# Moving VectorE's normalisations, a weight split and two low parts inside a hand-written order

## The chip, the cores and the metric

The kernel runs on one core of a Trainium2 chip. The metric is the device time in microseconds (us) of one launch. A core has five engines with instruction queues of their own, each worked off in order: TensorE (PE, with its weight loads as PEld), VectorE (DVE), ScalarE (ACT), GpSimd (POOL) and SyncE (SP, which here issues DMAs). They meet at semaphores.

## The reference, cut to what matters

One step of a hybrid decoder for 512 prompt tokens and 8 x 4 sample tokens. One input projection (1024 wide input) gives the queries, keys, values, gates and the gMLP's u and v. Keys and values of prompt and cache pages are compressed (`gelu(blocks @ w1 + b1) @ w2 + b2`); attention runs over the compressed, the selected and the window's keys; v is normalised and mixed along the tokens; two projections and an output projection follow.

```python
kc = compress(jnp.concatenate([gather_pages(ck_cmp), k_cmp], axis=1), lw['cmp_k'])
vc = compress(jnp.concatenate([gather_pages(cv_cmp), v_cmp], axis=1), lw['cmp_v'])
...
v_n = layernorm(jax.nn.gelu(v), lw['v_norm_g'], lw['v_norm_b'])
sgu = jax.nn.gelu(u) * spatial_gate(v_n, lw['w_spatial'], lw['b_spatial'])
pb = (sgu * jax.nn.silu(zb)) @ lw['w_pb']
```

## The kernel before

Matmuls are made in three passes: each float32 operand is split into a high part (rounded to fp32r) and a low part (what the rounding left), and hi x hi, hi x lo and lo x hi are added in PSUM. Weights come in slots (B0, ..., V1, U0, U1, ZA0, ZA1, ZB0, ZB1, RA0, ...), each in two halves, through three raw buffers.

`plan()` writes out one list, `ORDER`, of small steps. Every engine walks this same list and issues what a step holds for it, so the list sets each engine's queue; an engine for which a step holds nothing passes over it. What steps do:

- `main` (L1727): the three-pass matmuls of one group into one of two PSUM banks; its bank must have been read by the evacuation of the group two before, and its slot's low parts must be made. `part` is a slice of such a group. For slots ZA and ZB, ScalarE makes a tanh of the bank (L1108) and VectorE evacuates it (L1406, or L1408 and L1410), at the place of the group in the list.
- `split` (ACT L1030) makes the high part of half a slot, `low` (DVE L1293) its low part; at each `low`, SP loads the half slot three later into the raw buffer.
- `ln2, i` (L1360, L1361): the second half of v's normalisation for token tile i, two VectorE instructions on 512 columns. For i = 0 five short ones go ahead.
- `sp, i`: TensorE multiplies the normalised tile i by the spatial weights (L1863) into one of two transposing banks, VectorE adds the bias and multiplies (L1375 to L1385).
- `xt, c, n`: TensorE transposes gathered rows of compression chunk c (L1873, or L1877 for chunks 0 and 5, which hold the prompt) into the same two banks; for most chunks ScalarE makes the high part (L1145) and VectorE the low part (L1448); for chunk 5 VectorE only copies (L1431). A transposing bank is used again when it has been evacuated.
- `hid` (L1888, chunks 0 and 5, plain float32, 32 matmuls of 62 columns), `hidh` and `hidl` (L1909 to L1912, the others): the compression's first product. A gelu on ScalarE (L1158) and `kc` (PE L1925 or L1930, DVE L1460 on) follow. Chunks 0 to 4 are keys, 5 to 9 values.
- `w1hi, 1` (ACT L1134) and `w1lo, 1` (DVE L1419): high and low part of the values' w1. `hid, 5` uses the raw w1; `hidh, 6` is the first to need the parts.
- `s_mask, q` (L1520 to L1532): VectorE adds the masks to the decode scores of batch half q and makes the maxima; `s_exp` (ACT L1167 to L1172), `s_scale` (DVE L1537 to L1542), then `s_pt` (PE L1976 to L1978 and, into the next transposing bank, L1971).
- `cs, 0`: TensorE's compressed prompt scores into a transposing bank, VectorE's mask (L1576) evacuates it.

The list around the change, as it stands before: `ln2 0, ln2 1, xt 5, hidl 4, sp 0, w1hi 1, hid 5, kc 4, w1lo 1, sp 1, main 37, low U1/1, ln2 2, ln2 3, xt 6 ...`, where main 37 is the third of U0's four groups; `low ZB0/0, split ZB0/1, s_mask 0, main 49, low ZB0/1, s_exp 0, s_scale 0, main 50, main 51, split ZB1/0, s_pt 0, ...`; and `low RA0/0, split RA0/1, s_mask 1, main 57, low RA0/1, s_exp 1, s_scale 1, main 58, cs 0, main 59, split RA1/0, s_pt 1, main 60`. Main 49 and 50 are ZA1's last two groups, main 51 is ZB0's first; main 57 and 58 are ZB1's last two, main 59 and 60 RA0's first two. A slash gives the half of the slot.

Of the kernel before, what the change touches and what calls it, by code (L numbers as in the profile page):

```python
# [28 lines left out]
NT = TP // P  # L29
# [27 lines left out]
SLOT = {s[0]: n for n, s in enumerate(SLOTS)}  # L57
# [113 lines left out]
def plan():  # L171
    order, groups = [], []
# [20 lines left out]
    def main(count):  # L193
        for _ in range(count):
            if state["n"] >= len(groups):
                return
            g = groups[state["n"]]
            order.append(g)
            state["n"] += 1
            if by_rows(g):  # L200
                continue
            if g[1] == SLOT["V1"] and g[2]:
                order.append(("ln", g[2] - 1))
                if g[2] == NT - 1:
                    order.extend([("ln", NT - 1), ("ln", NT), ("lnr",)])
            at = [x for x in groups if x[1] == g[1] and not by_rows(x)].index(g)
            if 2 <= g[1] < len(SLOTS) - 1:

                step = 2 if len(g) == 5 else 1
                if at in (step, 2 * step):  # L210
                    order.append(("low", g[1] + 1, at // step - 1))
                if at in (0, step):
                    order.append(("split", g[1] + 1, at // step))
# [32 lines left out]
    def take():  # L246

        n = len(order)
        main(1)
        group, after = order[n], order[n + 1:]  # L250
        del order[n:]
        return group, after

    u0 = [("main", SLOT["U0"], 1, hf) for hf in range(2)]
    u1 = [("main", SLOT["U1"], a, hf) for a in range(2) for hf in range(2)]
    extra = {3: [("ln", NT), ("lnr",)], 4: [("ln2", 0), ("ln2", 1)], 6: [("sp", 2), ("sp", 3), ("ln2", 4)],
             7: [("sp", 4), ("mix", u0[0]), ("mix", u0[1])], 8: [("mix", u1[0]), ("mix", u1[1])], 9: [("mix", u1[2])]}
    order += [("w1hi", 0), ("xt", 0, 0)]
    main(3)
# [1 line left out]
    for c in range(1, NCH):  # L261
        behind = [("hidl", c - 1)] if c - 1 in PAIRS else []
        if c == 5:
            order += [("xt", 5, 0)] + behind + [("sp", 0), ("w1hi", 1), ("hid", 5), ("kc", 4), ("w1lo", 1), ("sp", 1)]
            main(1)
            order += [("ln2", 2), ("ln2", 3)]
            continue
        order += [("xt", c, 0), ("xt", c, 1)] + behind
        if c == 1:
            main(1)  # L270
        if c == 8:
            order.append(u1[0])
        s, after = take()
        order += [("part", s, 0, 5), ("xt", c, 2), ("part", s, 5, 7), ("xt", c, 3), ("part", s, 7, 8), ("kc", c - 1), ("hidh", c)]
        order += ([s] if c != 7 else []) + [x for x in after if x not in (("ln", NT), ("lnr",))] + extra.get(c, [])
    order += [("hidl", NCH - 1)]

    def keys(q, first, count):
        order.extend(("kt", q, k) for k in range(first, first + count))
# [9 lines left out]
    for q in range(NQ):  # L289
        for n, step in enumerate(("s_max", "s_turn", "s_imp", "s_mask", "s_exp", "s_scale")):  # L290
            if step == "s_scale":
                continue
            order += [(step, q)]
            if q == 0 and n in (1, 2):
                keys(1, 3 * n - 3, 3)
            if step == "s_exp":
                order += [("s_scale", q)]
                main(1)
                if q == NQ - 1:
                    order += [("cs", 0)]  # L300
            main(1)
        order += [("s_pt", q)]
        if q == 0:
            keys(1, 6, 3)
        main(1)
        order += [("s_pv", q)]
        if q == 0:
            keys(1, 9, 3)
        order += [("o_row", q)]
        if q == 0:  # L310
            main(1)
            order += [("s_out", q), ("qkS", 1)]

    assert 59 <= state["n"] <= 61
    units = [(i, y, jh) for i in TILES for y in range(2) for jh in range(2)]
# [69 lines left out]


ORDER, UNITS = plan()
WIDE = [u for u, x in enumerate(UNITS) if x[0] > 1]

# [1716 lines left out]
```

How the kernel before makes its waits and increments, by code:

```python
        def wait_main_bank(eng, n):  # L674
            if n >= 2:
                e = main_by[n - 2]
                eng.wait_ge(main_act if e == "act" else main_dve, count(main_by, n - 1, e))
# [1 line left out]
        def wait_t_bank(eng, t):  # L680
            if t >= 2:
                e = T_USE[t - 2]
                eng.wait_ge(t_act if e == "act" else t_dve, count(T_USE, t - 1, e))
# [1 line left out]
        def wait_evacuated(eng, t):  # L685
            e = T_USE[t]
            eng.wait_ge(t_act if e == "act" else t_dve, count(T_USE, t + 1, e))
# [1 line left out]
        def wait_main_read(eng, s):  # L690
            n = MAIN_AT[s]
            e = main_by[n]
            eng.wait_ge(main_act if e == "act" else main_dve, count(main_by, n + 1, e))
# [1 line left out]
        def wait_tmp_read(eng, k):  # L696
            s = list(FN_AT)[k]
            if SLOTS[s[1]][0].startswith("ZA"):
                wait_main_read(eng, s)
            else:
                eng.wait_ge(mix_fn, mix_count(k))
# [39 lines left out]
        def wait_moved(eng, u):  # L742
            u = moves_with(u)
            eng.wait_ge(p_moved[u % 4], 16 * BY_SYNC * (u // 4 + 1))
            eng.wait_ge(p_moved_pool[u % 4], 16 * (16 - BY_SYNC) * (u // 4 + 1))
# [11 lines left out]
            def load_raw(r):  # L758
                s, hf = divmod(r, 2)
                if s >= len(SLOTS):
                    return
                name, kind, c0, w = SLOTS[s]
                if r >= NRAW:
                    sp.wait_ge(lo_done, r - NRAW + 1)
                    g = rows_of((r - NRAW) // 2)
                    if by_rows(g):
```

## Time and profile before

| | us |
|---|---|
| median of 3 runs (lowest, highest) | 572.04 (571.91, 572.24) |
| the profiled execution, its own time | 575.16 |
| its span, first to last instruction | 573.3 |
| TensorE busy in the span | 546.7 |
| VectorE busy in the span | 344.7 |

The mean granted TensorE clock over the span is 0.988 of full speed. The profiled execution took 3.12 us more than the median of the runs.

### The profile page before, as it was taken

How to read it: one execution, taken by the hardware profiler on the slowest of the kernel's cores; microseconds unless marked ns; L12 is line 12 of the kernel's file. 1: busy time of each engine (PE TensorE's matmuls, PEld its weight loads, DVE VectorE, ACT ScalarE, POOL GpSimd, SP SyncE). 2: the span in 40 equal slices, each digit the busy share in tenths (PEclk: the TensorE clock that was granted, in tenths of full speed). 3: DMA queues.
4: the chain of work that ended last, by engine and by line, in shares of the span. 5: the costliest groups of instructions: out<-in, count | busy, mean ns of one | idle time of the engine just before them, and what ended most of it. 6: DMA issues, size and time to landing. Idle time of an engine off the chain costs nothing.

```text
span 573.3 us, 12929 instructions
## 1 busy us (share of the span) xinstructions
PE 546.7 (95%) x5214; PEld 495.0 (86%) x5214; DVE 344.7 (60%) x854; ACT 257.1 (45%) x585; POOL 134.9 (24%) x237
## 2 busy tenths in 40 slices
PE   6899999999988989999999999999999999999994
PEld 4899999999977889989698877767788999999994
DVE  5633322488749657758555577776864377773465
ACT  5533434445513343224124278677775352223333
POOL 0016323122101140454400025657335000000000
PEclk9999999999979999999999999999999999999998
DMA  9436822646225352487733145756445624405103
GB/s 301 180 115 208 266 71 73 209 143 211 81 75 186 116 163 74 145 256 281 242 114 88 38 111 153 180 130 157 118 114 133 171 74 147 141 8 185 39 11 148
DMA packets 60238, 81.06 MB, mean 141 GB/s; under 512 B 7505, under 2 KB 48913, under 8 KB 59922
## 3 DMA queue, kind: packets, MB, share of 16 engines
q1 hardware_dynamic: 49088, 49.97, 28.6%
q0 software_dynamic: 10368, 29.14, 16.7%
q10 hardware_dynamic: 722, 1.12, 0.5%
q8 instruction: 42, 0.69, 0.5%
q14 instruction: 18, 0.15, 0.1%
HBM read 65.23 MB, written 8.13 MB: 128 GB/s over the span
## 4 chain that ended last, share of the span: by engine, by line
PE 61%; DVE 5%; ACT 1%; issue 1%; ACTq 0%; DVEq 0%
PE m L1727 40%; PE so L2035 4%; PE so L2042 3%; PE so L1948 2%; PE so L1909 1%; PE t L1873 1%; PE so L1910 1%; PE so L1912 1%; PE so L1996 1%; DVE w_lo L1293 1%; PE m L1811 1%; PE so L2022 1%; PE t L2015 1%; PE t L1971 1%; PE t L2008 1%
## 5 line engine op out<-in xcount | busy, mean ns | idle before, releaser
L1727 PE MATMUL m<-h_hi,w_hi 128*128 128x272 f32 x448 | 133.8, 299 | 1.7 <-DVE w_lo L1293 1.7
L1727 PE MATMUL m<-h_hi,w_lo 128*128 128x272 f32 x448 | 129.2, 288 | 0.0
L1727 PE MATMUL m<-h_lo,w_hi 128*128 128x272 f32 x448 | 128.8, 287 | 0.0
L1727 PE MATMUL m<-w_hi,h_hi 128*128 128x256 f32 (+2 forms) x360 | 104.4, 290 | 2.8 <-issue 1.9
L1727 PE MATMUL m<-w_lo,h_hi 128*128 128x256 f32 (+2 forms) x360 | 101.8, 283 | 0.0
L1727 PE MATMUL m<-w_hi,h_lo 128*128 128x256 f32 (+2 forms) x360 | 101.7, 282 | 0.0
L1293 DVE TENSOR_TENSOR w_lo<-raw,w_hi 128x1024 fp32r<-128x1024 f32 (+2 forms) x62 | 71.1, 1153 | 42.9 <-ACT w_hi L1030 42.9
L1727 PEld LDWEIGHTS m<-h_hi,w_hi 128*128 128x128 f32 x448 | 84.4, 188 | 13.1 <-issue 11.6
L1727 PEld LDWEIGHTS m<-h_lo,w_hi 128*128 128x128 f32 x448 | 84.5, 189 | 0.0
L1727 PEld LDWEIGHTS m<-h_hi,w_lo 128*128 128x128 f32 x448 | 84.4, 188 | 0.0
L986 POOL DMA_DIRECT2D U<-p_turn x108 | 58.2, 546 | 103.4 <-DVE p_turn L1633 102.2
L1727 PEld LDWEIGHTS m<-w_hi,h_hi 128*128 128x128 f32 (+1 forms) x360 | 67.6, 188 | 4.5 <-issue 2.1
L1727 PEld LDWEIGHTS m<-w_lo,h_hi 128*128 128x128 f32 (+1 forms) x360 | 67.9, 189 | 0.1
L1727 PEld LDWEIGHTS m<-w_hi,h_lo 128*128 128x128 f32 (+1 forms) x360 | 67.7, 188 | 0.1
L1030 ACT CAST w_hi<-raw 128x1024 fp32r<-128x1024 f32 (+2 forms) x62 | 61.0, 990 | 0.5 <-DMA raw<-in_w_in 0.4
L1145 ACT CAST xt_sb<-t 64x512 fp32r<-64x512 f32 x56 | 32.5, 580 | 40.0 <-PE t L1873 38.8
L1448 DVE TENSOR_TENSOR xt_sb<-t,xt_sb 64x512 fp32r<-64x512 f32 x64 | 44.1, 689 | 10.0 <-PE so L1912 5.2
L1609 DVE CUSTOM_DVE_ANT_0 U<-so,cst 128x512 f32<-128x512 f32 (+3 forms) x64 | 28.7, 484 | 20.1 <-PE so L2035 20.1
L1202 ACT ACTIVATE U<-U,st 128x512 f32<-128x512 f32 (+3 forms) x64 | 30.7, 551 | 18.3 <-DVE st L1622 18.3
L1727 PE MATMUL m<-x_hi,w_lo 128*128 128x272 f32 x128 | 36.9, 288 | 0.0
L1727 PE MATMUL m<-x_hi,w_hi 128*128 128x272 f32 x128 | 36.8, 287 | 0.0
L1727 PE MATMUL m<-x_lo,w_hi 128*128 128x272 f32 x128 | 36.8, 287 | 0.0
(306 smaller groups left out, 945.7 us busy)
## 6 DMA issues: line engine op xcount, KB each, us to landing
raw<-in_w_in SPq DMA_DIRECT2D x36, 512.0 KB, 4.2
U<-in_x_p SPq DMA_DIRECT2D x8, 512.0 KB, 5.3
raw<-in_w_o SPq DMA_DIRECT2D x8, 512.0 KB, 3.5
U<-p_turn POOLq DMA_DIRECT2D x54, 64.0 KB, 2.6
U<-p_turn SPq DMA_DIRECT2D x42, 64.0 KB, 2.8
raw<-in_w_in SPq DMA_DIRECT2D x8, 256.0 KB, 3.2
raw<-in_w_pa SPq DMA_DIRECT2D x8, 256.0 KB, 3.9
raw<-in_w_pb SPq DMA_DIRECT2D x4, 512.0 KB, 3.4
```

The lines of the kernel that those rows point to most:

```text
L986: pool.dma_start(*block_move(s[1], n)).then_inc(p_moved_pool[s[1] % 4], 16)
L1030: ins = nc.scalar.copy(hi, x)
L1145: ins = nc.scalar.copy(turned(xt_hi, r, g, b), TB[t % 2][64 * g:64 * g + 64, :].rearrange("p (q o n) -> p q o n", q=4, o=2))
L1202: ins = nc.scalar.activation(pb[u][:, j, 0:n], pb[u][:, j, 0:n], ACT.Copy, scale=st[:, m + 12 + j:m + 13 + j])
L1293: ins = v.tensor_tensor(lo, x, hi.bitcast(F32), ALU.subtract)
L1448: ins = v.tensor_tensor(turned(xt_lo, r, g, b), TB[(t + m - n) % 2][64 * g:64 * g + 64, :].rearrange("p (q o n) -> p q o n", q=4, o=2), tu ...
L1609: v.tensor_tensor_reduce(pb[u][:, a, 0:n], S[k % 3][:, 0:n], cs("causal")[:, 512 - n:512], 1.0, -3e38, ALU.add, ALU.max, st[:, m + a:m + a ...
L1727: ins = mm(out, lhs(a, k), rhs(b, k), start=(k == 0 and a + b == 0), stop=(k == n - 1 and a == 1))
L1811: ins = mm(out[32 * j:32 * j + 32, 0:64], x, raw[:, r % NRAW, k % 4, 64 * j:64 * j + 64], start=(k == 0), stop=(k == KD - 1), skip_group_c ...
L1948: mm(SO[32 * b:32 * b + 32, 512 * a + P:512 * a + 512], q_quarters[r, f, QB * q + b, :], keys[:, f, :, :], start=(f == 0), stop=(f == 3), ...
L2035: mm(S[k % 3][:, 0:n], qT[r, 2 * jh + jj, tok(i)], kT[r, y, 0:n], start=True, stop=True).then_inc(p_scored, 1)
L2042: ins = mm(O[64 * g:64 * g + 64, 256 * jh:256 * jh + 256].rearrange("p (j a r) -> p j a r", j=2, a=4), v_tok[:, y, k, g * DH:(g + 1) * DH] ...
```

## The change

`ln2 1`, `ln2 2` and `ln2 3` and the values' `w1lo 1` are put between `w1hi 1` and `hid 5`, behind `sp 0`. Since `hid` holds nothing for VectorE, they stand on VectorE between `sp 0` and `kc 4`. Before, `ln2 1` stood ahead of chunk 5's copies, `w1lo 1` behind `kc 4`, and `ln2 2` and `ln2 3` behind `low U1/1`. Further on, `low ZB0/1` and `low RA0/1` are taken from behind `main 49` and `main 57` to directly ahead of `s_mask 0` and `s_mask 1`. No operation is added, removed or resized.

```diff
-    extra = {3: [("ln", NT), ("lnr",)], 4: [("ln2", 0), ("ln2", 1)], 6: [("sp", 2), ("sp", 3), ("ln2", 4)],
+    extra = {3: [("ln", NT), ("lnr",)], 4: [("ln2", 0)], 6: [("sp", 2), ("sp", 3), ("ln2", 4)],
...
         if c == 5:
-            order += [("xt", 5, 0)] + behind + [("sp", 0), ("w1hi", 1), ("hid", 5), ("kc", 4), ("w1lo", 1), ("sp", 1)]
+            order += [("xt", 5, 0)] + behind + [("sp", 0), ("w1hi", 1), ("ln2", 1), ("w1lo", 1), ("ln2", 2), ("ln2", 3), ("hid", 5),
+                                                ("kc", 4), ("sp", 1)]
             main(1)
-            order += [("ln2", 2), ("ln2", 3)]
             continue
...
+    for q, name in enumerate(("ZB0", "RA0")):
+        order.remove(("low", SLOT[name], 1))
+        order.insert(order.index(("s_mask", q)), ("low", SLOT[name], 1))
```

## Rows read from the trace of the kernel before

**Rows 1.** The page: busy time of TensorE, and the group of `low`.

```profile
PE 546.7 (95%) x5214; PEld 495.0 (86%) x5214; DVE 344.7 (60%) x854; ACT 257.1 (45%) x585; POOL 134.9 (24%) x237
...
L1293 DVE TENSOR_TENSOR w_lo<-raw,w_hi 128x1024 fp32r<-128x1024 f32 (+2 forms) x62 | 71.1, 1153 | 42.9 <-ACT w_hi L1030 42.9
```

**Rows 2.** The timeline of TensorE around chunk 5: start, duration, line, operation, [idle before].

```profile
160.93 1.13 PE L1863 MATMUL t<-wsT,U 128*128 128x128 f32 x8 [0.71 <-DVE U L1361]
163.97 7.06 PE L1888 MATMUL so<-U,za 128*128 128x62 f32 x32 [1.92 <-issue]
...
173.73 0.41 PE L1727 MATMUL m<-h_hi,w_hi 128*128 128x272 f32 x1
```

**Rows 3.** The timeline of VectorE around chunk 5.

```profile
160.70 0.75 DVE L1360 SCALAR_TENSOR_TENSOR U<-U,st,prm 128x512 f32<-128x512 f32 x1
...
162.15 1.72 DVE L1431 COPY U<-t 64x256 f32<-64x256 f32 x4
...
164.69 0.29 DVE L1385 TENSOR_TENSOR sg<-sg,U 128x128 f32<-128x128 f32 x1
172.13 0.73 DVE L1460 SCALAR_TENSOR_TENSOR U<-so,prm,cst 128x126 f32<-128x126 f32 x2 [7.15 <-PE so L1925]
...
173.11 2.35 DVE L1419 TENSOR_TENSOR w_lo<-za,w_hi 128x1024 fp32r<-128x1024 f32 x2
...
180.40 2.81 DVE L1448 TENSOR_TENSOR xt_sb<-t,xt_sb 64x512 fp32r<-64x512 f32 x4
```

**Rows 4.** The timeline of TensorE at chunk 6's transposes.

```profile
176.87 1.03 PE L1873 MATMUL t<-cst,U 128*128 128x128 f32 x8
...
181.84 0.66 PE L1873 MATMUL t<-cst,U 128*128 128x128 f32 x4 [2.06 <-DVE xt_sb L1448]
```

**Rows 5.** The timeline of ScalarE from chunk 5 to chunk 6.

```profile
160.69 1.98 ACT L1134 CAST w_hi<-za 128x1024 fp32r<-128x1024 f32 x2
...
177.50 2.37 ACT L1145 CAST xt_sb<-t 64x512 fp32r<-64x512 f32 x4
```

**Rows 6.** Stretches: busy time of each engine, granted clock, DMA share, GB/s.

```profile
160.20:163.60 3.40, 1.15 (x9) 0.97 (x8) 3.32 (x7) 2.35 (x3) 0.00 (x0) 1.00 0.80 271
163.60:173.84 10.24, 9.87 (x49) 9.46 (x49) 2.95 (x8) 0.31 (x1) 0.00 (x0) 0.50 0.01 2
173.84:177.20 3.36, 3.36 (x30) 3.36 (x29) 3.33 (x6) 0.14 (x1) 0.00 (x0) 1.00 0.00 0
```

**Rows 7.** Line L1888: `hid 0` and `hid 5`, ns min/median/max, first and last start.

```profile
L1888 PE MATMUL so<-sg,U x32: 218/275/275, 106.6 to 110.0; 128*128 128x62 f32 x32
...
L1888 PE MATMUL so<-U,za x32: 421/421/445, 164.0 to 170.6; 128*128 128x62 f32 x32
```

**Rows 8.** The timeline of VectorE at the first decode mask.

```profile
263.05 0.43 DVE L1406 SCALAR_TENSOR_TENSOR za<-tmp,m 128x272 f32<-128x272 f32 x1
263.39 1.22 DVE L1293 TENSOR_TENSOR w_lo<-raw,w_hi 128x1024 fp32r<-128x1024 f32 x1
...
267.13 0.25 DVE L1542 TENSOR_SCALAR U<-U,gate_row 128x63 f32<-128x63 f32 x1
```

**Rows 9.** The timeline of TensorE behind the first decode mask.

```profile
264.75 0.36 PE L1727 MATMUL m<-h_hi,w_hi 128*128 128x272 f32 x1 [0.90 <-DVE w_lo L1293]
...
267.83 0.27 PE L1976 MATMUL t<-cst,U 128*32 128x128 f32 x1
```

**Rows 10.** The timeline of ScalarE behind the first decode mask.

```profile
263.17 1.18 ACT L1167 ACTIVATE U<-U,st 128x1056 f32<-128x1056 f32 x1 [1.89 <-DVE st L1532]
```

**Rows 11.** The timeline of VectorE behind the second decode mask.

```profile
301.40 0.43 DVE L1408 SCALAR_TENSOR_TENSOR tmp<-tmp,m 128x272 f32<-128x272 f32 x1
...
306.47 0.41 DVE L1576 TENSOR_TENSOR U<-t,cst 128x248 f32<-128x248 f32 x1
```

**Rows 12.** The timeline of TensorE behind the second decode mask.

```profile
303.59 0.36 PE L1727 MATMUL m<-h_hi,w_hi 128*128 128x272 f32 x1 [0.81 <-DVE w_lo L1293]
...
307.01 0.60 PE L1971 MATMUL t<-cst,U 128*128 128x128 f32 x4
```

## The prediction

> **What bounds the kernel now.** The page comes first: TensorE is busy for 546.7 of 573.3 us, VectorE for 344.7 [rows 1]. A VectorE change can pay only where TensorE stands idle or runs slowly, so next I read TensorE's timeline for idle time, and where the edits lie there are five places. Ahead of `sp 0` it is idle for 0.71 us and ahead of `hid 5` for 1.92 [rows 2]; between chunk 6's transposes for 2.06, released by VectorE's low part [rows 4]; behind the two decode masks for 0.90 and 0.81, both put down to `low` [rows 9, 12]. Then VectorE's timeline beside it: it idles for 7.15 us while `hid 5` runs, and has a queue of work on both sides of that hole [rows 3]. Last the stretches: right behind the gaps of 0.71 and 1.92 the granted clock is 0.50 from 163.6 to 173.8, which is 1.2 of 2.4 GHz, though TensorE is busy for 9.87 of those 10.24 us [rows 6]. `hid 5` pays most of it: 32 matmuls in 7.06 us, where `hid 0`, of the same shape, went from first to last start in 3.4 at full clock [rows 2, 7].
>
> The sums below are made in the profiled execution, which took 575.16 us with a span of 573.3. That is 3.1 above the median, 572.04, and I carry differences over to the median as they are.
>
> **First edit, the start of `hid 5`.** It waits for chunk 5's copies on VectorE, which began at 162.15, took 1.72 and ended at 163.87; TensorE began 0.10 later [rows 2, 3]. The row says only "issue" for this wait; I take the copies, because of that 0.10. `ln2 1` ran right ahead of them, from 160.70, and leaves: 162.15 - 160.70 = 1.45. The copies end at 162.42 and `hid 5` begins at 162.52. TensorE's idle time there goes from 0.71 + 1.92 = 2.63 to 1.18; the 0.71, a wait for `ln2 0`, stays.
>
> **The hole's new load.** VectorE's share of `sp 0` ended at 164.98, 1.11 behind the copies [rows 3]; now at 163.53. Behind it stand three `ln2` of 1.45 and `w1lo` of 2.35 [rows 3]: 6.70 in all, to 170.23. `w1lo` doesn't wait, since ScalarE's high part ended at 160.69 + 1.98 = 162.67 [rows 5]. What is queued behind: `kc 4`, which VectorE got at 172.13, 1.10 after the end of `hid 5` at 171.03 [rows 2, 3]. If `hid 5` ends before 169.1, `kc 4` and the rest of `sp 1` wait for the hole's load. TensorE meets that only at chunk 6's second transposes, which need `sp 1`'s bank. The edit issues no other DMA: SP does nothing in `ln2` or `w1lo`, and the store that POOL makes behind `ln2 4` keeps its place.
>
> **The clock in between.** No row shows the new pattern. Bounds: the clock falls at 163.6 and returns at 173.8 as before, or never falls. With the fall kept, 1.08 us of `hid 5` (162.52 to 163.60) run at full clock and do what takes 2.16 at half; 7.06 - 2.16 = 4.90 remain, so it ends at 168.50 instead of 171.03. From its end to main 37 were 2.70, all at half clock: main 37 begins at 171.20. It took 176.87 - 173.73 = 3.14 at full clock [rows 2, 4]; until 173.84 it gets 1.32 of that done, and ends at 173.84 + 1.82 = 175.66, which is 1.21 earlier. Of the 1.45, then, 0.24 goes back.
>
> **Chunk 6.** From its first transposes to the third were 181.84 - 176.87 = 4.97, because VectorE, behind `low`, `ln2 2` and `ln2 3`, came to the low parts only at 180.40 [rows 3, 4]. With both `ln2` gone VectorE is ready at 170.23 + 0.98 (`kc 4`, 172.13 to 173.11) + 1.11 (`sp 1`) + 1.15 (`low`) = 173.47, ahead of the transposes, and ScalarE is late next: its casts began 0.63 behind the transposes and four took 2.37 [rows 4, 5]. Two casts, 1.19, free VectorE for the first bank, 1.41 (half of 2.81), and 0.05 pass to TensorE: 3.28. That saves 1.69.
>
> First edit with the fall kept: 1.21 + 1.69 = 2.9 saved. With no fall on either side I rebuild before: `hid 5` ends at 163.97 + 3.5 = 167.5, `kc 4` follows at 168.5, and VectorE's queue of 0.98, 2.35, 1.11, 1.15 and 2.90 ends at 177.0; the first bank is free at 178.4. After, 173.47 + 1.41 = 174.9. That is 3.5. I take 3.2, halfway.
>
> **Second edit.** On its face it takes away 0.90 and 0.81. But main 51 needs two things: `low ZB0/1`, and the bank that VectorE's evacuation of main 49 frees (L1406 at 263.05). Before, the order was mask, evacuation, `low`; `low` ended at 264.61 and TensorE began at 264.75 [rows 8, 9]. After, it is `low`, mask, evacuation: the same three on one engine, so the evacuation ends where `low` ended. Saved: nothing.
>
> What is later is the mask, by one `low`: 1.15 [rows 1]. ScalarE's exponentials wait for it and begin at 264.32 instead of 263.17 [rows 10]; `s_scale` ended at 267.38 [rows 8] and now at 268.53. `s_pt` on TensorE began at 267.83 behind main 51 [rows 9], so 0.45 of the delay is covered by main 51, and it begins at 268.6: 0.75 lost.
>
> At the second mask main 59 gains a little, since the evacuation of main 57 needs just its first instruction (301.40, 0.43 long [rows 11]) to free the bank, now at 302.98, and TensorE could begin near 303.1 instead of 303.59 [rows 12]. But `s_pt`'s second transposes reuse the bank that `cs 0`'s mask evacuates on VectorE, behind `s_scale`: that ended at 306.88 [rows 11], now at 308.03, and TensorE, which began them at 307.01 [rows 12], begins at 308.1. Lost: 1.05, the gain at main 59 included. Together 1.8. Behind both places TensorE runs on without such a gap, so nothing gives it back. Bounds: 0 if main 51 and 59 cover all of it, and a gain of 1.7 if `low` alone was what TensorE waited for; I take 1.8, as the bank waits follow from the list. SP's loads of the two half slots start some 3 us earlier and pass no other DMA in the list; POOL does nothing in these steps.
>
> **Sum.** 3.2 - 1.8 = 1.4 saved: 572.04 - 1.4 = 570.6. Own range of this case: 2.9 - 1.8 = 1.1 to 3.5 - 1.8 = 1.7, so 570.3 to 570.9.
>
> **Rivals.**
> The clock falls before but not after, or returns earlier. For: idle time ahead of `hid 5` more than halves, and `hid 0`, behind a full stretch, kept its clock [rows 7]. Against: `hid 5` kept TensorE busy without a gap and the clock stayed at half [rows 6], so work of this kind doesn't bring it back. If it is back at main 37, that ends at 171.20 + 3.14 = 174.34, 2.53 earlier, plus 1.69: 4.2. With no fall VectorE sets the pace: 181.84 - 174.9 = 6.9. Less 1.8: 2.4 to 5.1 saved, 569.6 to 566.9. The Trainium skill (TensorE: Matmul & The Clock Gate, Why this matters for your kernels) advises against idle gaps between bursts of matmuls, as they return TensorE to half rate; by that rule the shorter gap would spare the fall and the time would be this rival's lower end, while the busy stretch at half clock shows that gaps are not the whole of it here.
>
> The moved low parts were the wait. For: the profile names L1293 as releaser at both places [rows 9, 12]. Against: the evacuation ahead of it, moved behind. 3.2 + 0 to 3.2 + 1.7 saved: 568.8 to 567.1.
>
> `hid 5` didn't wait for the copies. For: the row says "issue" [rows 2]. Then 1.69 of chunk 6 stands against 1.8: 572.1, no change.
>
> Slower: the clock falls after the change where in the runs it did not before. For: the profiled execution stands 3.1 above the median, and without the fall its chunk 6 would come 181.84 - 178.4 = 3.4 earlier, so the runs may not have the fall; `hid 5` now stands next to `sp 0`, both short of work for TensorE. Against: less idle time. Price: 181.84 - 2.9 = 178.9 after against 178.4 before, 0.5 lost, plus 1.8: 574.3. It decides as soon as the fall lasts through `hid 5`.
>
> **How the numbers follow.** The forecast 0.50, the spared clock 0.28, the low parts as the wait 0.09, no wait for the copies 0.06, the new fall 0.07. The prediction is the first one's 570.6. The range goes down to the spared clock's 566.9 and up to 571.5, the forecast with 0.6 for what the two terms may be off; it leaves out the last two and some edge, under 2 in 10. A measurement here can tell about 0.2% (1.1 us) from no change, that is below 570.9 or above 573.2. The forecast lies at that bound: 0.32 of its 0.50 count as faster, 0.18 as the same. Faster: 0.32 + 0.28 + 0.09 = 0.69; same: 0.18 + 0.05 = 0.23; slower: 0.07 + 0.01 = 0.08.
>
> **What would show it.** `hid 5` some 1.45 earlier right behind the copies; VectorE's hole of 7.15 gone; chunk 6's third transposes 3.3 behind the first, with ScalarE's casts ahead of them; the granted clock between 163 and 174; the gap ahead of main 51 as long as before, now released by L1406; `s_pt` beginning behind an idle TensorE, and L1971 at the second mask released by L1576. Wrong would be: no gap ahead of main 51, the clock whole, or `hid 5` where it was.

## The result, and the profile after

The changed kernel takes 567.25 us (566.59 to 567.56, 4 runs) against 572.14 before: a ratio of 0.9905, 95% interval 0.9881 to 0.9929. (The ratios of this document weigh every run and not the medians alone, so they can differ from the ratio of the medians by some 0.001.) That is 4.9 us faster where 1.4 was forecast. The time lies in the range given, but the gain is three and a half times the forecast one. It lies within the price of a rival, the spared clock (2.4 to 5.1 us).

The page of the kernel after, its first row of busy time and the row of the granted clock:

```profile
PE 541.5 (96%) x5214; PEld 490.5 (87%) x5214; DVE 345.1 (61%) x854; ACT 257.4 (46%) x585; POOL 135.0 (24%) x237
...
PEclk9999999999999999999999999999999999999998
```

TensorE does the same 5214 matmuls in 541.5 us of busy time instead of 546.7 [rows 1] (545.0 in a second trace of before, below): not less waiting alone, but the same work in less busy time. The timeline of TensorE around chunks 5 and 6 after the change, answering to [rows 2, 4] (lines stand 4 further down than before):

```profile
161.16 1.13 PE L1867 MATMUL t<-wsT,U 128*128 128x128 f32 x8 [0.72 <-DVE U L1365]
162.75 3.75 PE L1892 MATMUL so<-U,za 128*128 128x62 f32 x32 [0.46 <-issue]
...
167.94 0.37 PE L1731 MATMUL m<-h_hi,w_hi 128*128 128x272 f32 x1
...
171.03 0.60 PE L1877 MATMUL t<-cst,U 128*128 128x128 f32 x4
172.63 0.66 PE L1877 MATMUL t<-cst,U 128*128 128x128 f32 x4 [0.99 <-DVE sg L1389]
...
175.06 0.66 PE L1877 MATMUL t<-cst,U 128*128 128x128 f32 x4
```

`hid 5` takes 3.75 us instead of 7.06, and main 37 begins at 167.94 instead of 173.73. A new wait of 0.99 stands between chunk 6's first and second transposes, released by `sp 1` on VectorE (L1389). The stretches of the same place, columns as in [rows 6]:

```profile
160.40:163.80 3.40, 2.22 (x19) 2.05 (x18) 3.29 (x9) 2.35 (x3) 0.00 (x0) 1.00 0.84 276
163.80:174.00 10.20, 9.21 (x80) 8.74 (x79) 9.86 (x16) 2.54 (x6) 0.44 (x1) 1.00 0.00 0
```

The clock doesn't fall here. In the stretch ahead of 163.8, TensorE is busy for 2.22 us, where it was 1.15 [rows 6]. VectorE is now busy for 9.86 of 10.20 us. Its timeline, answering to [rows 3]:

```profile
160.93 1.72 DVE L1435 COPY U<-t 64x256 f32<-64x256 f32 x4
...
165.13 2.35 DVE L1423 TENSOR_TENSOR w_lo<-za,w_hi 128x1024 fp32r<-128x1024 f32 x2
...
170.30 0.73 DVE L1464 SCALAR_TENSOR_TENSOR U<-so,prm,cst 128x126 f32<-128x126 f32 x2
...
173.63 2.80 DVE L1452 TENSOR_TENSOR xt_sb<-t,xt_sb 64x512 fp32r<-64x512 f32 x4
```

The hole of 7.15 us is gone; `kc 4` (L1464) follows the moved work without idle time of its own, and chunk 6's low parts begin at 173.63 instead of 180.40. At the decode masks, TensorE first, then VectorE, then ScalarE (answering to [rows 8 to 12]):

```profile
256.61 0.39 PE L1731 MATMUL m<-h_hi,w_hi 128*128 128x272 f32 x1 [0.54 <-DVE za L1410]
...
260.61 0.27 PE L1980 MATMUL t<-cst,U 128*32 128x128 f32 x1 [0.72 <-DVE U L1546]
...
293.89 0.40 PE L1731 MATMUL m<-h_hi,w_hi 128*128 128x272 f32 x1 [0.25 <-DVE tmp L1412]
...
297.89 0.27 PE L1980 MATMUL t<-cst,U 128*32 128x128 f32 x1 [0.72 <-DVE U L1546]
...
298.95 0.33 PE L1975 MATMUL t<-cst,U 128*128 128x128 f32 x1 [0.57 <-DVE U L1580]
```

```profile
250.87 2.35 DVE L1297 TENSOR_TENSOR w_lo<-raw,w_hi 128x1024 fp32r<-128x1024 f32 x2
...
256.12 0.43 DVE L1410 SCALAR_TENSOR_TENSOR za<-tmp,m 128x272 f32<-128x272 f32 x1
...
298.48 0.41 DVE L1580 TENSOR_TENSOR U<-t,cst 128x248 f32<-128x248 f32 x1
```

```profile
256.25 1.18 ACT L1171 ACTIVATE U<-U,st 128x1056 f32<-128x1056 f32 x1 [2.75 <-DVE st L1536]
```

Both low parts of ZB0 now stand together, ScalarE waits 2.75 us for the mask where it waited 1.89 [rows 10], the evacuation of main 49 (L1410) has become what main 51 waits for (0.54 us, where a second trace of before has 0.62), and `s_pt` has idle time ahead of it that it did not have: 0.72 at both masks, and 0.57 more for the bank of `cs 0`.

### The profile page after: what moved, and what is told of

Its sections match the earlier page's. It is cut to its first block, busy times and chain, and to the rows that moved or that the text cites. A ratio compares the mean times of both kernels' runs of the same rounds, so it can differ in the third digit from the quotient of the medians.

```text
span 565.3 us, 12929 instructions
## 1 busy us (share of the span) xinstructions
PE 541.5 (96%) x5214; PEld 490.5 (87%) x5214; DVE 345.1 (61%) x854; ACT 257.4 (46%) x585; POOL 135.0 (24%) x237
## 4 chain that ended last, share of the span: by engine, by line
PE 82%; DVE 10%; issue 4%; ACT 2%; DMA 1%; ACTq 0%; DVEq 0%
PE m L1731 55%; PE so L2039 4%; PE so L2046 3%; PE so L1913 3%; PE so L1914 2%; PE so L1916 2%; PE t L1877 2%; PE m L1815 2%; PE so L1952 1%; DVE w_lo L1297 1%; PE so L2000 1%; DVE xt_sb L1452 1%; PE t L1757 1%; PE so L2026 1%; PE t L2019 1%
```

## The experiments

Medians in us, with the ratio to the kernel before and its 95% interval; the runs of the kernel before that they stand beside have medians of 572.08 to 572.19. Line numbers in the rows below shift by a few lines from kernel to kernel.

| run | median | ratio (interval) |
|---|---|---|
| before_again | 571.89 | 0.9991 (0.9976, 1.0007) |
| first_only | 565.31 | 0.9876 (0.9856, 0.9896) |
| second_only | 573.97 | 1.0043 (1.0026, 1.0060) |
| one_norm | 567.82 | 0.9934 (0.9912, 0.9956) |
| other_three | 571.43 | 0.9988 (0.9972, 1.0004) |
| filled | 571.81 | 0.9989 (0.9975, 1.0003) |
| late_hid | 573.00 | 1.0008 (0.9993, 1.0023) |
| first_lows | 564.14 | 0.9849 (0.9826, 0.9871) |
| filled_wide | 570.58 | 0.9969 (0.9956, 0.9981) |
| after_again | 567.61 | 0.9914 (0.9895, 0.9932) |
| first_only_again | 565.86 | 0.9901 (0.9876, 0.9925) |
| first_lows_again | 564.80 | 0.9876 (0.9854, 0.9898) |

The theory is that the forecast missed the clock: the idle time ahead of `hid 5` brings it down before the change, and moving `ln2 1` away spares it. It has three rivals: `hid 5`'s own matmuls of few columns bring the clock down; or the gain is VectorE's shorter queues; or the second edit pays.

**before_again.** No edit.

> The kernel before, unchanged, profiled once more. If the clock's fall at chunk 5 belongs to the kernel, it stands here too: the granted clock 0.50 for some 10 us from about 163.6, hid 5 in about 7.06 us. If it was one execution's accident, hid 5 takes about 3.7 us and the clock stays whole. The two other places where the first trace of before lost time against the trace of after, 1.3 us ahead of chunk 8's hidh (212.4 to 213.8) and 1.8 us in the second decode scores (280 to 286), should be gone if they were accidents, since the first trace stood 3.1 us above its median.

The stretch of the fall (columns as in [rows 6]), then `hid 5` and chunk 6's first and third transposes on TensorE's timeline:

```profile
163.93:174.17 10.24, 9.97 (x49) 9.56 (x50) 2.96 (x8) 0.31 (x1) 0.00 (x0) 0.50 0.01 2
```

```profile
164.20 7.06 PE L1888 MATMUL so<-U,za 128*128 128x62 f32 x32 [1.91 <-issue]
...
177.15 1.03 PE L1873 MATMUL t<-cst,U 128*128 128x128 f32 x8
...
182.07 0.66 PE L1873 MATMUL t<-cst,U 128*128 128x128 f32 x4 [2.00 <-DVE xt_sb L1448]
```

The fall belongs to the kernel: it is in both traces, and no run of before beside the experiments has a mean clock above 0.991, where the changed kernel's four have 0.995 to 0.997. The two other losses of the first trace are gone: matmul by matmul, this trace is 1.3 us ahead at chunk 8's `hidh` and 1.8 more in the second decode scores, 3.1 in all, and its span is 570.1. So what stood above the median in the first trace was not this fall. The second trace serves as before from here on.

**first_only and second_only.** The two edits apart; each is the diff above without the other half.

> Only the first edit (three normalisations and w1lo moved); the two low parts stay behind main 49 and main 57. If the second edit costs what the prediction said (0.75 and 1.05 us), this is 1.7 us below the changed kernel, about 565.5. If the moved low parts were what TensorE waited for, it is up to 1.7 above it, about 568.9. If they are hidden, it is the same, 567.2.

> Only the second edit (the two low parts ahead of the masks) on the kernel before. By the prediction's step 1.7 us slower, about 573.9, with the waits ahead of main 51 and 59 not shorter by more than 0.5 and new idle time ahead of s_pt. By the rival (the low parts were the wait) about 570.4.

The first edit alone gives 565.31, the second alone costs 1.9 us. Second_only's TensorE shows why, at `s_pt` of both masks:

```profile
267.13 0.27 PE L1980 MATMUL t<-cst,U 128*32 128x128 f32 x1 [0.72 <-DVE U L1546]
...
305.45 0.66 PE L1975 MATMUL t<-cst,U 128*128 128x128 f32 x4 [0.57 <-DVE U L1580]
```

The start-up, the first 25 us or so, differs a little from trace to trace, here by 0.22. With that taken out, second_only's matmuls stand 0.81 later than before_again's from the first of these on; then 0.56 is won ahead of main 59, and 0.91 and 0.72 are lost at the second mask: 1.9 in all. The prediction's 1.8 stands; the rival that the low parts were the wait falls.

**one_norm.** `ln2 1` alone is moved.

```diff
-    ... 4: [("ln2", 0), ("ln2", 1)], ...
+    ... 4: [("ln2", 0)], ...
-    ... ("sp", 0), ("w1hi", 1), ("hid", 5), ("kc", 4), ...
+    ... ("sp", 0), ("w1hi", 1), ("ln2", 1), ("hid", 5), ("kc", 4), ...
```

> Only ln2 1 moved, from ahead of chunk 5's copies to behind sp 0; w1lo, ln2 2, ln2 3 and the low parts stay where they were before. If the shorter idle time spares the clock, hid 5 takes 3.7 us at full clock, VectorE's old queue behind it (kc 4, w1lo, sp 1, low, ln2 2 and 3) sets chunk 6's third transposes at about 177.3, and it is some 4.7 us faster, 567.4. If the clock is not what counts and the earlier start alone does, 1.2 to 1.5 us, 570.8.

```profile
163.53 3.75 PE L1888 MATMUL so<-U,za 128*128 128x62 f32 x32 [0.46 <-issue]
...
177.64 0.66 PE L1873 MATMUL t<-cst,U 128*128 128x128 f32 x4 [2.78 <-DVE xt_sb L1448]
```

One VectorE step of 1.45 us, moved, is worth 4.3 us (572.08 - 567.82). `hid 5` runs at full clock; chunk 6's third transposes wait 2.78 for VectorE's old queue and still come 4.44 earlier than in before_again.

**other_three.** The first edit without that piece.

```diff
-    ... ("sp", 0), ("w1hi", 1), ("hid", 5), ("kc", 4), ("w1lo", 1), ("sp", 1)]
+    ... ("sp", 0), ("w1hi", 1), ("w1lo", 1), ("ln2", 2), ("ln2", 3), ("hid", 5), ("kc", 4), ("sp", 1)]
-            order += [("ln2", 2), ("ln2", 3)]
```

> The first edit without its first piece: w1lo, ln2 2 and ln2 3 go into the hole, ln2 1 stays ahead of chunk 5's copies, the low parts stay. If the clock falls because of the idle time ahead of hid 5, it falls here as before, and only chunk 6's shorter wait is saved: 1.7 us, about 570.4. If the shorter queues on VectorE are the gain and the clock is not, most of the first edit's gain stands, about 566 to 568.

```profile
166.14 7.06 PE L1887 MATMUL so<-U,za 128*128 128x62 f32 x32 [1.91 <-issue]
...
180.39 1.03 PE L1872 MATMUL t<-cst,U 128*128 128x128 f32 x8
...
183.78 0.66 PE L1872 MATMUL t<-cst,U 128*128 128x128 f32 x4 [0.45 <-DVE xt_sb L1447]
```

```profile
165.36:179.01 13.65, 12.87 (x62) 12.46 (x63) 9.98 (x18) 0.31 (x1) 0.00 (x0) 0.50 0.00 1
```

The clock falls as before, and the gain is 0.8 us, not distinct from none. Chunk 6 itself gained as forecast (third transposes 3.39 behind the first, 4.92 in before_again), but the fall lasted 13.65 here and main 37, at half clock for longer, gave 1.3 of it back. Shorter VectorE queues without the clock are worth little.

**late_hid.** The first edit, with idle time of TensorE put back ahead of `hid 5`: it is made to wait for `ln2 1` too, for 3.02 us, where it waits 1.91 in before_again.

```diff
+                    if c == 5:
+                        pe.wait_ge(vn_ready, 2)
                     wait_evacuated(pe, T_AT[("xt", c, 0)])
```

> The first edit alone, with hid 5 made to wait for ln2 1 as well, which ends some 2.6 us after the copies; the low parts stay. VectorE's order is that of the first edit, only TensorE's idle time is back, longer than before. If the idle time brings the clock down, it falls, hid 5 takes about 7 us and the time is near 571.4, 6 us above the first edit alone. If the clock does not depend on it, only the later start costs, 2.6 us less what VectorE's queue covers (it sets chunk 6 anyway): about 566 to 568.

```profile
165.73 7.06 PE L1890 MATMUL so<-U,za 128*128 128x62 f32 x32 [3.02 <-DVE U L1361]
```

```profile
164.36:178.01 13.65, 12.28 (x59) 11.87 (x60) 9.43 (x15) 0.31 (x1) 0.00 (x0) 0.50 0.01 1
```

With VectorE's order that of the first edit and only the idle time back, the clock falls and 7.7 us go (573.00 against 565.31), 1.6 more than expected; 1.0 of that is main 37, as the fall is again the longer one. The 2.6 us by which `hid 5` begins later can't make 7.7 alone.

**filled and filled_wide.** The kernel before, with extra matmuls (into a bank that nobody reads) in the idle time ahead of `hid 5`; nothing is left out. filled has 14 of them with 272 columns, as below, filled_wide 8 with 512.

```diff
+                    if c == 5:
+                        for j in range(14):
+                            mm(O[:, 0:272], h_hi[:, j % 8, 0:P], h_hi[:, j % 8, 0:272], start=True, stop=True)
                     wait_evacuated(pe, T_AT[("xt", c, 0)])
```

> The kernel before with 14 extra matmuls (272 columns, into a PSUM bank that nobody reads yet) ahead of hid 5's wait, where TensorE stood idle for 1.92 us; nothing is moved. If the idle time brings the clock down, the clock stays whole, hid 5 takes 3.7 us, and the sum of the prediction without a fall gives 178.4 for chunk 6's third transposes against 181.84: 3.4 us faster, 568.7. If hid 5's own sparse matmuls bring it down, or the clock plays no part, 572.1 or a little slower.

> As filled, with 8 extra matmuls of 512 columns in place of 14 of 272, so with fewer instructions. In filled's trace chunk 6's third transposes stood 3.8 us earlier, start-up taken out, and 1.3 us went at an idle wait in the decode scores at 245.8 that the kernel before does not have, with an instruction packet on its queue just ahead of it. If that wait came from the added instructions' shift, it goes or is smaller here, and the kernel is 2 to 4 us faster than before. If filling the gap is worth little in itself, it stays near 571.8.

TensorE in filled_wide, then a stretch of it:

```profile
165.30 3.78 PE L1891 MATMUL so<-U,za 128*128 128x62 f32 x32
...
179.44 0.66 PE L1873 MATMUL t<-cst,U 128*128 128x128 f32 x4 [2.79 <-DVE xt_sb L1448]
...
247.07 0.39 PE L1727 MATMUL m<-h_hi,w_lo 128*128 128x272 f32 x1 [0.67 <-issue]
```

```profile
180.21:183.62 3.41, 3.41 (x18) 2.99 (x17) 1.98 (x3) 2.06 (x4) 0.94 (x1) 0.50 1.04 412
```

The work of `hid 5` is untouched, it begins where it did (the later start-up taken out), and it runs at full clock: its matmuls don't bring the clock down, the idle time does. In both traces chunk 6's third transposes stand 2.6 to 2.7 earlier than in before_again although all matmuls behind the start-up stood 1.05 to 1.15 later, so filling won 3.7 to 3.8 up to there. As times, filled is a miss (no change, 3 us less than expected) and filled_wide keeps 1.6 us, also less than expected. The traces show where the rest went: the later start-up; a second, short fall behind chunk 6's wait, 0.9 to 1.05 us; and an idle "issue" behind the decode scores, 1.26 in filled and 0.67 in filled_wide. A packet of the instruction queue moves just ahead of that wait, but one moves at the same place of the work in before_again too, without a wait. Whether the added instructions made the wait and the later start-up was not settled; one_norm, with no added instruction, started up 0.78 later.

**first_lows, and the repeats on one chip.** The first edit, and in place of the second the first low parts go ahead of an evacuation, into time in which VectorE waited or turned keys (`kt`, one of which moves too).

```diff
+    for q, name in enumerate(("ZB0", "RA0")):
+        order.remove(("low", SLOT[name], 0))
+        order.insert(order.index(("s_imp", q)) + 1, ("low", SLOT[name], 0))
+    order.remove(("kt", 1, 5))
+    order.insert(order.index(("kt", 1, 6)), ("kt", 1, 5))
```

> The first edit, and in place of the second another: the first low parts of ZB0 and RA0 go ahead of the evacuations of main 48 and main 56 (behind the importance step), and one key transpose moves behind s_pt 0; so the masks begin earlier instead of later. If VectorE's whole queue (evacuation, low, mask, evacuation, low) is what TensorE waits for at main 51 and 59, both waits (0.90 and 0.81) go and nothing is delayed: 1.7 us below the first edit alone, about 563.8. If only the place of the second low part counts, it equals the first edit alone.

> The changed kernel, unchanged, on the chip of the other three. 567.2; the clock whole at chunk 5 in its profile; about 1.8 us above the first edit alone.

> The first edit alone once more, beside the changed kernel on one chip: 565.3 to 565.5, 1.7 to 1.9 below the changed kernel, the price of the second edit.

> The first edit with the first low parts moved, once more, beside the first edit alone on one chip: 1.7 below it, 563.6, as the traces' ledger says (0.75 ahead of main 51, 0.98 ahead of main 59). If the two waits are worth less than their length, between 0 and 1.7.

TensorE at main 51 and 59 in first_lows_again, and VectorE's low part and mask ahead of main 51:

```profile
256.25 0.36 PE L1733 MATMUL m<-h_hi,w_hi 128*128 128x272 f32 x1
...
292.18 0.37 PE L1733 MATMUL m<-h_hi,w_hi 128*128 128x272 f32 x1
```

```profile
248.87 1.23 DVE L1299 TENSOR_TENSOR w_lo<-raw,w_hi 128x1024 fp32r<-128x1024 f32 x1
...
251.56 0.41 DVE L1526 CUSTOM_DVE_ANT_1 U<-so,penalty 128x256 f32<-128x256 f32 x1
```

No idle time stands ahead of either group any more. On one chip the changed kernel takes 567.61, the first edit alone 565.86, with the first low parts moved 564.80. The second edit's price is 1.75 as a time, and 2.0 at the matmuls of the two masks. The other move's gain is 1.7 at the matmuls (some 0.75 ahead of main 51 and 0.99 ahead of main 59) and 1.1 to 1.2 between the medians, whose intervals overlap. This is the best version run, 1.2% to 1.5% below the kernel before. The spared clock is not certain in every execution: of first_only_again's six, one took 569.0 at a mean clock of 0.987, as low as in runs of before, and no trace shows where.

## Why the prediction was wrong

- **The clock in between** is the step that failed. It gave two bounds, the fall kept or no fall at all, and the sum then took 3.2 us as the value halfway between a fall on both sides and a fall on neither, so that the clock itself paid nothing; a fall spared by the change was left to a rival at 0.28. The runs show that rival: the fall is there in both traces of before, not after. From before_again to after, `hid 5`, `kc 4`, `sp 1` and the start of main 37 alone bring 4.7 us, where the forecast with the fall kept lost 0.24.
- The ground given against it, that `hid 5` kept TensorE busy and the clock stayed at half, mixed up bringing the clock back with keeping it. The same matmuls keep it in after, one_norm and filled_wide. `hid 0` in [rows 7], which had kept its clock, was the better evidence.
- **The start of `hid 5`**: 1.45 forecast, 1.45 found between the traces. It did wait for the copies.
- **The hole's new load**: forecast to 170.23, `kc 4` began at 170.30 in a trace with a 0.23 later start-up. That it would hold up chunk 6's second transposes by way of `sp 1`'s bank was named; TensorE stood idle for 0.99 us there.
- **Chunk 6**: 1.69 forecast, 0.89 found (175.06 - 171.03 = 4.03 instead of 182.07 - 177.15 = 4.92). With the clock kept, the transposes came so early that VectorE's queue and not ScalarE set the pace: its low parts began at 173.63 and had freed the first bank only at 173.63 + 1.40 = 175.03. With the fall kept, as in other_three, it was 1.53 (183.78 - 180.39 = 3.39). The rival's sum without a fall after the change, 6.9 to that point, had VectorE set the pace and was right: 7.0.
- **Second edit**: 1.8 lost forecast, 1.75 to 2.0 found, by the two waits named.
- The rival with the new fall took the first trace's 3.1 us over the median as a sign that the runs have no fall. Before_again has the fall and none of the 3.1.

The whole, from before_again to after at matmuls that match: 7.0 won up to chunk 6, some 0.3 lost at the first decode scores, 2.0 lost net at the masks, 4.8 won in the end. As a time it was 4.9.

The Trainium skill (TensorE: Matmul & The Clock Gate, Why this matters for your kernels) advises against idle gaps between bursts of matmuls, since they return TensorE to half rate. The trace agrees where it counted: with 1.18 us of idle time in place of 2.63 ahead of `hid 5`, the clock stayed. But the section warns of gaps longer than the two ahead of the fall, which were 0.71 and 1.91 us; by its length of gap alone the fall itself would not have been expected here.

## What to carry to other kernels

Where a stretch at half clock stands right behind idle time of the bottleneck engine, price the two together: an edit that shortens the idle time by 1.45 us was worth 4.3, since the work behind it at half clock cost about double (`hid 5` 7.06 us instead of 3.75). When several results of one engine are waited for, moving one of them ahead of the others saves nothing; look for the first point at which that engine had time to spare and move work there, as the first low parts show. Take a second trace of the kernel before, if one stands above its median, and judge an edit of several parts by its parts: here one half paid 6 to 7 us and the other cost 1.75 to 2.0.

## What the runs showed of the hardware

The clock did not follow the length of one gap. One_norm waited 2.78 us ahead of chunk 6's third transposes and kept its clock in the trace; filled_wide waited 2.79 at the same place and fell to half for 3.41. The fall ahead of `hid 5` lasted 10.24 us in the traces of before and 13.65 in late_hid and other_three. In the traces of other_three and first_lows the clock also fell for 3.4 us at 18.6, near the start, and these executions stood 2.2 and 1.2 us above the medians of their kernels. And the first trace of before lost 3.1 us at two places at which no other trace does. What decides these was not tried.
